# Turning the attention's probabilities with a DMA transpose and no longer on TensorE, in an eight-core decoder trunk

**Trace summary.** One profiled execution on the slowest core, in us unless ns is written; L12 is line 12 of the kernel. 1 busy time (PEld: TensorE's weight loads), 2 busy tenths in 40 slices (PEclk: granted clock), 3 DMA queues, 4 the chain that ended last, 5 costly groups with the idle time before them and its releaser, 6 DMA issues.

```text
span 2583.5 us, 47341 instructions; the slowest of 8 cores (2575.4 to 2583.5 us)
## 1 busy us (share of the span) xinstructions
PE 2508.5 (97%) x17358; PEld 1420.7 (55%) x17424; DVE 1558.2 (60%) x3140; ACT 723.4 (28%) x2204; POOL 158.7 (6%) x292
## 2 busy tenths in 40 slices
PE   6999999999999999999999999999999999999997
PEld 5644544454447555555544755555554666666643
DVE  0356565566772666566588256666668546665578
ACT  0222222223332232322143232222223222323210
POOL 1000000000000000000000000000000000000100
PEclk9999999999999999999999999999999999999999
DMA  9433433336344434434533544444363454445552
GB/s 145 82 66 58 73 59 67 62 62 205 117 126 95 72 60 74 74 58 74 133 153 110 123 73 82 74 82 75 67 183 112 133 99 88 82 83 90 98 189 102
DMA packets 71108, 249.32 MB, mean 97 GB/s; under 512 B 7024, under 2 KB 24880, under 8 KB 59936
## 3 DMA queue, kind: packets, MB, share of 16 engines
q0 software_dynamic: 56064, 151.41, 35.0%
q1 hardware_dynamic: 14080, 94.67, 9.8%
q10 hardware_dynamic: 736, 0.20, 0.0%
HBM read 355.93 MB, written 45.78 MB: 155 GB/s over the span
## 4 chain that ended last, share of the span: by engine, by line
PE 86%; DVE 5%; DMA 5%; issue 2%; ACT 1%; POOL 0%; DVEq 0%; SPq 0%; ACTq 0%; POOLq 0%
PE ps L514 60%; PE ps L626 15%; PE ps L738 3%; PE ps L577 2%; PE ps L548 2%; DMA sb_scr<-lnb 1%; PE ps L563 1%; DMA sb_bufA<-xt 1%; DMA sb_bufA<-wout 1%; DMA sb_wbuf<-win 1%; PE ps L647 1%; DVE sb_scr L1043 1%; DMA sb_bufB<-wout 1%; DVE sb_bufA L1025 0%; ACT sb_scr L850 0%
## 5 line engine op out<-in xcount | busy, mean ns | idle before, releaser
L514 PE MATMUL ps<-sb_bufA,sb_wbuf 128*128 128x480 bf16 (+6 forms) x4638 | 856.6, 344 | 4.7 <-ACT sb_bufA L814 1.8
L514 PE MATMUL ps<-sb_bufB,sb_wbuf 128*128 128x432 bf16 (+7 forms) x4862 | 809.5, 327 | 6.4 <-ACT sb_bufB L814 3.5
L514 PEld LDWEIGHTS ps<-sb_bufA,sb_wbuf 128*128 128x128 bf16 x4640 | 443.6, 97 | 389.2 <-issue 15.3
L514 PEld LDWEIGHTS ps<-sb_bufB,sb_wbuf 128*128 128x128 bf16 x4864 | 464.9, 97 | 329.2 <-issue 16.2
L781 ACT ACTIVATE sb_Sf<-sb_Sf,sb_negm 128x129 f32<-128x129 f32 x608 | 236.8, 392 | 236.2 <-DVE sb_negm L945 235.8
L1203 POOL DMA_DIRECT2D sb_wbuf<-win x202 | 107.4, 533 | 2105.2 <-PE ps L514 1476.6
L936 DVE SCALAR_TENSOR_TENSOR sb_band<-sb_dm,ps 128x512 f32<-128x512 bf16 (+1 forms) x352 | 199.1, 607 | 33.4 <-PE ps L548 33.4
L626 PE MATMUL ps<-sb_wres,sb_bufB 128*128 128x512 bf16 x937 | 217.2, 379 | 1.7 <-issue 0.8
L626 PE MATMUL ps<-sb_wres,sb_bufA 128*128 128x512 bf16 x842 | 196.0, 380 | 1.7 <-issue 0.8
L886 ACT ACTIVATE sb_scr<-ps 128x432 f32<-128x432 f32 (+6 forms) x192 | 97.8, 510 | 323.9 <-PE ps L514 316.4
L1155 DVE SCALAR_TENSOR_TENSOR sb_scr<-sb_scr,ps 128x432 f32<-128x432 f32 (+6 forms) x96 | 55.6, 580 | 176.9 <-ACT sb_scr L886 176.9
(11 more groups left out here) (180 smaller groups left out, 2139.4 us busy)
## 6 DMA issues: line engine op xcount, KB each, us to landing
sb_wbuf<-win POOLq DMA_DIRECT2D x202, 512.0 KB, 5.1
sb_wres<-wout POOLq DMA_DIRECT2D x48, 512.0 KB, 8.0
xres<-sb_bufA SPq DMA_DIRECT2D x20, 1024.0 KB, 4.3
sb_bufB<-xres SPq DMA_DIRECT2D x18, 1024.0 KB, 4.9
sb_bufA<-xin SPq DMA_DIRECT2D x11, 1024.0 KB, 4.8
xres<-sb_bufB SPq DMA_DIRECT2D x10, 1024.0 KB, 4.1
sb_bufA<-xres SPq DMA_DIRECT2D x9, 1024.0 KB, 5.3
y<-sb_bufB SPq DMA_DIRECT2D x8, 1024.0 KB, 3.9
```

The costliest lines, as they stand in the source:

```text
L514: ins = h.matmul(ps[bank][:, 0:n], lhsT=w[:, kc, :], rhs=hcols(l, kc, s, n), start=(kc == 0), stop=(kc == 15))
```

**Timings so far.**

| | before |
|---|---|
| time, median of 3 runs | 2593.78 us (2592.17 to 2599.0) |
| profiled execution | 2585.22 us, span of the slowest core 2583.5 us |
| TensorE busy | 2508.5 us, 97% |
| VectorE / ScalarE busy | 1558.2 us, 60% / 723.4 us, 28% |
| granted TensorE clock, mean of core 0 | 0.996 |
| weight loads by GpSimd's queue (q0) | 35.0% of the 16 DMA engines |
| hardware queue q1 | 9.8% |
| PE L563, turning | x608, 48.3 us busy, 219 ns each (they overlap) |
| PE L577, weighted sum | x1216, 50.8 us busy, 9.1 us idle before it, put down to L978 |
| DVE L978, masking | x176, 611 ns each, 77.8 us idle before it, put down to L563 |

**Computes.**

```python
def sink_attention(q, k, v, dist, mask, sinks):
    s = einsum('...qkgd,...skd->...kgqs', q, k) * scale
    s = where(mask, s - slopes * dist, NEG_INF)
    m = maximum(s.max(-1, keepdims=True), sink)
    p = exp(s - m)
    denom = p.sum(-1, keepdims=True) + exp(sink - m)
    p = (p / denom).astype(v.dtype)
    return einsum('...kgqs,...skd->...qkgd', p, v)

for l in range(DEPTH):          # 4 layers
    q, k, v, g_a, b_g, u, g_c = split_projection(xp, w_in[l])
    o_att = prompt_window_attention(q, k, v, sinks[l])
    cy, c_state = causal_conv(u, conv_w[l], 0)
    xp = combine(xp, o_att, b_g * cy, g_a, g_c, w_out[l], ln_g[l], ln_b[l])
```

**Modification.** Item T leaves TensorE. SP's queue gets one DMA per group: it waits until the group's probabilities are written and the masking of the group before is done, and writes the turned squares over the second band buffer. VectorE masks from there; its waits on TensorE's turning become waits on that DMA. TensorE's waits that guarded the PSUM bank move from T to PV. The DMAs of a layer's groups, 88 in all four layers, stand in SP's queue ahead of the layer's loads of x.

```diff
         P = band[0][:, :, :].rearrange("p t s -> p (t s)").bitcast(BF16).rearrange("p (t e s) -> p t e s", t=4, e=2)
+        PT = band[1][:, :, :].rearrange("p t s -> p (t s)").bitcast(BF16)
...
-        ptps = ps[PB][:, :].bitcast(BF16)
...
-                    elif kind == "T":
-                        _, i, c, b0, nb = item
-                        gs = GROUP0[l] + i
-                        e.wait_ge("const_dve", 2)
-                        e.wait_ge("p_done", gs + 1)
-                        e.wait_ge("gated", gs)
-                        e.wait_ge("s_gated", 16 * l)
-                        for t in range(nb):
-                            for ee in range(2):
-                                ins = h.transpose(out=ptps[:, (t * 2 + ee) * 128:(t * 2 + ee + 1) * 128],
-                                                  in_=P[:, t, ee, :], identity=identb[:, :])
-                        ins.then_inc(sems["pt_psum"], 1)
                     elif kind == "PV":
...
                         e.wait_ge("pt_sbuf", 2 * gs + 2)
+                        e.wait_ge("gated", gs)
+                        e.wait_ge("s_gated", 16 * l)
...
# VectorE, score_half of the next group
-                        e.wait_ge("pt_psum", gs)
+                        e.wait_ge("pt_dma", 16 * gs)
...
# VectorE, T
-                        e.wait_ge("pt_psum", gs + 1)
+                        e.wait_ge("pt_dma", 16 * (gs + 1))
                         e.wait_ge("pv_done", gs)
                         for sc in range(2):
                             h.tensor_tensor(out=PTm[sc][:, 0:256 * nb].rearrange("p (t q) -> p t q", q=128),
-                                            in0=ptps[:, 0:256 * nb].rearrange("p (t q) -> p t q", q=128),
+                                            in0=PT[:, 0:256 * nb].rearrange("p (t q) -> p t q", q=128),
                                             in1=tri[:, sc:sc + 1, :].broadcast_to([128, 2 * nb, 128]),
                                             op=ALU.mult).then_inc(sems["pt_sbuf"], 1)
...
# SP, in each layer after the sample's new v rows are stored, before load_x(0)
+                for i, (_, _, nb) in enumerate(GROUPS[l]):
+                    gs = GROUP0[l] + i
+                    e.wait_ge("pt_sbuf", 2 * gs)
+                    e.wait_ge("p_done", gs + 1)
+                    h.dma_start(out=PT[:, 0:256 * nb].rearrange("p (t q) -> p t q", q=128),
+                                in_=P[:, 0:nb, :, :].rearrange("p t e s -> p (t e s)"),
+                                transpose=True).then_inc(sems["pt_dma"], 16)
```

More of the change, by code:

```diff
@@ L329 @@
      "conv_mask",
-     "scores", "sink_col", "biased", "folded", "neg_max", "exp_done", "recip", "p_done", "pt_psum", "pt_sbuf", "pv_done",
+     "scores", "sink_col", "biased", "folded", "neg_max", "exp_done", "recip", "p_done", "pt_dma", "pt_sbuf", "pv_done",
      "gated",
```

**Outcome.** Slower: a run takes 2.6% more time than it did.

The changed kernel takes 2666.57 us (median), the kernel before, run beside it, 2596.39 us. The ratio is 1.0263 (95% interval 1.0242 to 1.0285): 2.6% slower. The forecast was 2655 us.

A forecast was written before the change was run, and what follows sets the result against it. The prediction took TensorE's instruction stream in the attention stage to bound the kernel. Some 38 us gained against 77 to 133 us of overruns gave 40 to 95 us slower, taken as 62: 2655 us, range 2560 to 2830 us.

The forecast's parts named there:

- The direction and the size: Whole kernel: 62 us slower, 2655 us; chances 0.68 slower by over 0.3%, 0.10 within 0.3%, 0.22 faster by over 0.3%.
- The form of the sum: TensorE in the attention stage: at most some 38 us gained, 77 to 133 us lost to late transfers in 88 groups.
- overrun of the slack: TensorE at the weighted sum: transfers of 5 to 6 us overrun by 0.9 to 1.5 us a group on average.
- The gain from taking the turning out: TensorE's stream: 608 transposes removed, about 34 us, plus 3 to 8 us idle; at most some 38 us.
- The slack: Normalizing's end to weighted sum: 6.3 us on average; less maskings and removed transposes, 4.7 us left for the transfer.
- The length of a transfer: The new DMA transpose, one per group, up to 256 KB beside 512 KB weight loads: 5 to 6 us.
- The strongest case for the other side: Transfer about as fast as a plain one, 3 us, overrunning 6 us in all: about 2562 us; no chance of its own.
- VectorE's standing in its order: VectorE waits in order for the transfer and frees the projections' banks later; counted inside 40 to 95 us slower.

**Why the prediction was right, and where its steps were not.**

**The main cause of the slowdown.** The DMA transposes land late where they share the DMA engines with GpSimd's weight loads, and TensorE waits for them. TensorE's idle time ahead of the weighted sums rose from 9.1 to 93.2 us. With the loads held back until each transpose had landed, and the same bytes, the landing went from a median of 4.1 to 2.7 us, that wait to 33.1 us, and the time from 70 us above the kernel before to 15 us above it (2600.57 against 2585.73 us, one run). With the weight loads cut to a sixteenth of their columns the changed kernel took 2575.81 us (one run), level with the kernel before with the same cut, 2580 us. Not all of the cost is the loads': that is still 19 us more than the kernel with the turning taken out and nothing in its place (2556.8 us).

**The direction and the size** were forecast: 62 us slower, 2655 us; it became 70 us slower (2596.39 to 2666.57), inside the range of 2560 to 2830 us, whose upper end has no sum behind it. The form of the sum, a small fixed gain against an overrun of the slack group by group, held. Its terms for the gain, the slack and the length of a transfer were mis-sized and the clock was missing. These errors partly cancelled, so it is in part luck that the number came so near.

**The gain from taking the turning out** was put at 34 us of instructions and 3 to 8 us of idle time, "at most some 38 us" in all, though these terms add up to as much as 42. With the turning taken out and nothing in its place the kernel took 2556.8 us against 2584.6 us: 28 us. TensorE's busy time fell by 29.1 us, and of what it came sooner to the weighted sum 8 us were lost there in waiting for VectorE's masking (9.1 to 17.1 us). The step took the instructions and the waits beside them as pure gain and did not ask which wait comes next.

**The slack**, the time from the end of the normalizing to the weighted sum, was read in sixteen groups as 6.3 us on average. Over all 88 groups of the same trace it is 6.8 us (3.4 to 11.6 us). The forecast's sum over all of them, for a transfer of 5 to 6 us in every group, is an overrun of 56 to 106 us and not 77 to 133 us.

**The length of a transfer** was estimated at 5 to 6 us for every group, from its small pieces and the loads beside it. There is no such typical transfer. With no load packets beside it, its last packet comes 2.2 us (3 blocks) or 2.8 us (4 blocks) after the normalizing on average, and beside more than 3 us of load packets 6.0 or 7.1 us on average, up to 9.7 us. The strongest case for the other side named in the forecast, a transfer as fast as a plain one, was thus true of about half of the groups (48 of 88 had under 1 us of load packets beside them, and averages of 2.2 to 2.8 us). The forecast mistook a distribution with a tail for one number in the middle; its 77 to 133 us of overrun came out as 84 us more waiting, near it because slack and length were both off: hardly any overrun in the fast half, large ones in the tail. The Trainium skill, "Advanced Engine Details and Errata", section "X-Bar Transpose (TRN2)", says that transpose DMAs are as fast as regular ones; for a transfer that runs alone this case agrees (192 or 256 KB in 2.7 us with cut loads, where a plain 128 KB store of the kernel before took 2.9 us). The Trainium skill, "DMA: Bandwidth & Descriptors", section "Queues, rings and completion order", says that each DMA engine takes turns between the queues that have work for it, a packet at a time. The growth from 2.2 to 6.0 us as load packets fill the interval agrees with such sharing, as do the 2.7 us with the same number of load packets at a fifth of the bytes; no run here tells how the turns are cut.

**The clock** was not in the sum. Where TensorE waited 5.3 us in one piece, the granted clock fell from 1.00 to 0.50 (2.4 to 1.2 GHz) and stayed low over the next 3.3 us of work. Over the whole kernel it was 0.981 to 0.986 on the eight cores, where it had been 0.996 on core 0. With TensorE's instructions the same, its busy time is 2509.2 us in the changed kernel and 2479.4 us without any turning: 29.8 us, over a quarter of what the transfer cost, and 29.1 us of it lie in stretches at the lower clock. So the sum that was measured from the kernel without turning to the changed one is 76.1 us of waiting and 29.8 us of slower work, 105.9 us against 104.7 us of span (slowest core against slowest core; on core 1 of both 67.9 and 21.4 us, against 91.3 us).

**VectorE's standing in its order** was said to free the projections' banks later and was counted inside the range. In the changed kernel it did not show. The idle time ahead of the two groups of projections (L514) that wait for freed banks was 4.7 and 6.4 us before and 2.8 and 6.3 us after. With the weighted sum moved one projection later, VectorE still waited 165.7 us for transfers, the idle time ahead of the projections was 13.6 us in all, 4.5 us more than in the changed kernel, and the kernel took 2570.4 us, 14 us less than the one before.

**What stays open.** 29.9 us of the waiting ahead of the weighted sums fall to groups whose transfer had landed more than 0.9 us before the masking began. With the weight loads held back until the transfers had landed 16.7 us of this kind are left, and with no transfer at all 17.1 us of waiting remain, so this much seems to come from VectorE's other work; no experiment moved that work. The fifth of the transfer's cost that stays with the weight loads cut to a sixteenth is, on core 0, 14.9 us more waiting at the weighted sum and 6.3 us more busy time than without any turning; no run took it apart further.

**What to carry to other kernels.**

A transfer that stands in for work of the busiest engine is priced by its slowest landings, not by its median. List the other transfers that can be in flight at that moment, and compare the landing beside them with the slack of each group. If the slack is short in some groups, move the consumer: here one projection item more between the masking and the weighted sum turned 70 us of loss into 14 us of gain. And add to each long wait of TensorE the lower clock of the work that follows it.

**What the runs showed of the hardware that was not expected.**

- A DMA transpose from SBUF to SBUF of six or eight 128x128 bf16 squares lands in 2.7 us (median of 88, from issue) while no heavy load is in flight, and in about 9 us behind two weight loads of 512 KB; the longest took 9.7 us from the end of the normalizing to its last packet, and 12.2 us in the kernel with the weighted sum later. The weight loads themselves hardly slowed (median 5.1 us before, 5.2 us after).
- 76 us more waiting of TensorE, in pieces of up to 8.9 us, came with 30 us more busy time for the same 16816 matmuls, 29.1 us of it at the lower clock. In the kernel with the weighted sum later, with 16.8 us of waiting there, only 3.8 us of added busy time lie at the lower clock.
- The order of TensorE's short items has a price of its own: the scores of a group took 0.115 us more right behind a projection than behind a weighted sum, 10.1 us in 88 groups.
